# Norm and gate outputs transposed by SBUF-to-SBUF DMA in an eight-core hybrid decoder step

### Which function is being tuned?

```python
def rms_norm(x, g):
    xf = x.astype(jnp.float32)
    y = xf * lax.rsqrt(jnp.mean(xf * xf, axis=-1, keepdims=True) + EPS)
    return (y * g.astype(jnp.float32)).astype(x.dtype)

def trunk(x, ...):
    for i in range(DEPTH):                                  # 2
        h = rms_norm(x, norm_g[i, 0])
        if i % N_MIXERS == 0:
            m, vr = spatial_gate_mixer(h, ...)              # gelu(h @ w_in), layer_norm, causal mix over 128 tokens, @ w_out
        else:
            m, S = gla_mixer(h, ...)                        # gated linear attention
        x = x + rms_norm(m, norm_g[i, 1])
        h = rms_norm(x, norm_g[i, 2])
        x = x + rms_norm(swiglu(h, ffn_w13[i], ffn_w2[i]), norm_g[i, 3])

def gla_mixer(x, w_in, w_gate_up, b_gate, out_norm_g, w_out, s0):
    ...
    o, S = gla_chunk_scan(qh, kh, vh, gh, s0)
    o = rms_norm(o, out_norm_g).reshape(B, L, GLA_VALUE_DIM).astype(x.dtype)
    o = o * jax.nn.silu(g_out)
    return o @ w_out, S
```

### Which lines change?

In norm_in and og_transpose the eight 128-column blocks are no longer transposed on PE into a PSUM bank and multiplied by the norm weight on the way out of it. A transposing DMA from SBUF to SBUF, issued on SP, writes the transposed rows to their destination, and VectorE multiplies them there in place. The transfer has six semaphore keys in turn and is told to the scheduler as 262144 bytes.

```diff
+    flips = [0]
+
+    def flip(dst, view, np_):
+        flips[0] += 1
+        P.op(SP, lambda e: e.dma_start_transpose(out=dst, in_=rz(view)), [view], [dst], 0.06,
+             dma="fl%d" % (flips[0] % 6), nbytes=262144)
+
     def norm_in(T, gi):
...
         hr = Res("hb")
         act(part(hr, np_, 0, D), T.x, AF.Copy, scale=c(2, np_))
-        tb = Res("ps")
-        transposes([(PV(tb, 128, np_, kc * np_, bf=True), part(hr, np_, kc * 128, (kc + 1) * 128)) for kc in range(8)], np_)
-        tt(T.h, PV(tb, 128, 8 * np_, 0, bf=True, shape=np_), gT[:, GI[gi], :].unsqueeze(2).to_broadcast([128, 8, np_]),
+        flip(T.h, part(hr, np_, 0, D), np_)
+        tt(T.h, T.h, gT[:, GI[gi], :].unsqueeze(2).to_broadcast([128, 8, np_]),
            ALU.mult)
...
     def og_transpose(np_, og_, dst):
-        tb = Res("ps")
-        transposes([(PV(tb, 128, np_, kc * np_, bf=True), og_(kc * 128, (kc + 1) * 128)) for kc in range(8)], np_)
+        flip(dst, og_(0, D), np_)
+        d4 = dst.rearrange("p (a b) c -> p a b c", b=2)
         gsrc = gnT.unsqueeze(1).to_broadcast([128, 4, 2])
-        P.op(DVE, lambda e: e.tensor_tensor(
-            out=dst.rearrange("p (a b) c -> p a b c", b=2),
-            in0=rz(PV(tb, 128, 8 * np_, 0, bf=True)).rearrange("p (a b c) -> p a b c", b=2, c=np_),
-            in1=gsrc.unsqueeze(3).to_broadcast([128, 4, 2, np_]), op=ALU.mult),
-            [PV(tb, 128, 8 * np_, 0, bf=True), gnT], [dst], 0.16 + 8 * np_ * 0.00104)
+        P.op(DVE, lambda e: e.tensor_tensor(out=d4, in0=d4, in1=gsrc.unsqueeze(3).to_broadcast([128, 4, 2, np_]),
+                                            op=ALU.mult), [dst, gnT], [dst], 0.16 + 8 * np_ * 0.00104)
```

### What did one profiled run look like?

One profiled execution on the slowest core, in us unless ns is written; L12 is line 12 of the kernel. 1 busy time (PEld: TensorE's weight loads), 2 busy tenths in 40 slices (PEclk: granted clock), 3 DMA queues, 4 the chain that ended last, 5 costly groups with the idle time before them and its releaser, 6 DMA issues.

```text
span 1796.2 us, 27127 instructions; the slowest of 8 cores (1777.3 to 1796.2 us)
## 1 busy us (share of the span) xinstructions
PE 1703.5 (95%) x9719; PEld 836.7 (47%) x9719; DVE 707.4 (39%) x1190; ACT 604.8 (34%) x1072; POOL 232.8 (13%) x332
## 2 busy tenths in 40 slices
PE   2799999999989999999997999999998999999998
PEld 1345444444446654444443444444444556544443
DVE  1567441212326664222344664311143455511122
ACT  2433341112337663222234323311133567411110
POOL 2210120001112121000010201100012112100000
PEclk9899999999989999999998999999999999999999
DMA  9955155535090069666659962744606304853511
GB/s 190 139 84 75 25 76 78 71 50 81 1 146 8 1 100 154 135 124 133 167 140 186 149 101 36 106 71 68 94 16 95 58 1 63 143 78 49 81 47 49
DMA packets 144183, 155.73 MB, mean 87 GB/s; under 512 B 7394, under 2 KB 137044, under 8 KB 144052
## 3 DMA queue, kind: packets, MB, share of 16 engines
q0 software_dynamic: 116576, 111.47, 44.3%
q1 hardware_dynamic: 27476, 42.53, 8.1%
HBM read 246.89 MB, written 18.55 MB: 148 GB/s over the span
## 4 chain that ended last, share of the span: by engine, by line
PE 86%; DMA 9%; issue 2%; DVE 1%; POOL 1%; ACT 1%; SPq 0%; DVEq 0%; POOLq 0%; ACTq 0%
PE ps L566 83%; DMA t<-gla_w_in 3%; DMA t<-sg_w_in 3%; PE ps L580 2%; DMA sgvp<-t 1%; DMA sts<-t 1%; ACT t L508 1%; DMA t<-st_in 1%; PE ps L564 1%; POOL t L542 1%; DVE t L519 1%; DVE t L534 0%; POOL t L588 0%; SPq L588 0%; DMA t<-xp 0%
## 5 line engine op out<-in xcount | busy, mean ns | idle before, releaser
L566 PE MATMUL ps<-t,t 128*128 128x512 bf16 (+7 forms) x8887 | 1660.5, 344 | 46.6 <-DMA t<-gla_w_in 12.7
L566 PEld LDWEIGHTS ps<-t,t 128*128 128x128 bf16 (+4 forms) x8887 | 784.9, 99 | 881.3 <-issue 110.7
L508 ACT ACTIVATE t<-ps 128x512 bf16<-128x512 f32 (+6 forms) x609 | 363.4, 608 | 837.4 <-PE ps L566 790.9
L519 DVE TENSOR_TENSOR t<-t,ps 128x512 bf16<-128x512 bf16 x188 | 123.5, 657 | 447.8 <-PE ps L566 444.4
L534 DVE SCALAR_TENSOR_TENSOR t<-ps,t,t 128x512 bf16<-128x512 f32 (+5 forms) x216 | 166.8, 798 | 92.6 <-POOL t L542 67.2
L508 ACT ACTIVATE t<-t 128x1024 bf16<-128x1024 f32 (+1 forms) x148 | 114.2, 776 | 246.9 <-DVE t L534 118.9
L542 POOL TENSOR_TENSOR t<-t,t 128x1 f32<-128x1 f32 (+2 forms) x170 | 107.1, 632 | 660.5 <-DVE t L527 660.2
L519 DVE TENSOR_TENSOR t<-t,t 128x512 bf16<-128x512 bf16 (+8 forms) x212 | 159.4, 772 | 29.8 <-ACT t L508 22.3
L588 POOL DMA_DIRECT2D t<-ffn_w x72 | 63.4, 881 | 662.8 <-PE ps L566 641.6
L519 DVE TENSOR_TENSOR t<-ps,t 128x1024 bf16<-128x1024 bf16 (+2 forms) x84 | 89.7, 1074 | 145.3 <-PE ps L580 127.8
L527 DVE TENSOR_SCALAR t<-t 128x1 f32<-128x1 f32 (+2 forms) x170 | 25.2, 150 | 210.1 <-ACT t L508 209.4
(11 more groups left out here) (31 smaller groups left out, 110.7 us busy)
## 6 DMA issues: line engine op xcount, KB each, us to landing
t<-ffn_w POOLq DMA_DIRECT2D x56, 1024.0 KB, 12.8
t<-sg_w_in POOLq DMA_DIRECT2D x16, 1024.0 KB, 21.1
t<-gla_w_in POOLq DMA_DIRECT2D x12, 1024.0 KB, 17.9
t<-xp SPq DMA_DIRECT2D x16, 512.0 KB, 10.8
t<-sg_w_out POOLq DMA_DIRECT2D x8, 1024.0 KB, 16.7
t<-st_in SPq DMA_DIRECT2D x64, 128.0 KB, 3.3
sts<-t SPq DMA_DIRECT2D x64, 128.0 KB, 4.2
yp<-t SPq DMA_DIRECT2D x16, 512.0 KB, 2.8
```

The costliest lines, as they stand in the source:

```text
L508: return e.activation(out=rz(out), in_=rz(in_), func=func, scale=scale, **kw)
L519: return P.op(eng, lambda e: e.tensor_tensor(out=rz(out), in0=rz(a), in1=rz(b), op=op), [a, b], [out], cost, prio=prio)
L566: ins_ = e.matmul(o, rz(l), rz(r), start=a, stop=b)
```

### How fast was the old version?

| | |
|---|---|
| median of 3 runs | 1795.62 us (1791.27 to 1796.64) |
| profiled execution | 1797.74 us, span of its slowest core 1796.2 us |
| span of the cores | 1777.3 to 1796.2 us |
| granted TensorE clock | 0.982 to 0.986 |
| PE busy | 1703.5 us (95%) |
| DVE / ACT / POOL busy | 707.4 (39%) / 604.8 (34%) / 232.8 us (13%) |
| chain that ended last | PE 86%, DMA 9%, issue 2%, DVE 1%, POOL 1% |
| DMA | 155.73 MB in 144183 packets; queue q0 44.3%, q1 8.1% of 16 engines' span |

### What happened to the run time?

Slower: a run takes 2.9% more time than it did.

| | before | after |
|---|---|---|
| median | 1795.6 us (1791.27 to 1796.64) | 1869.12 us (1846.92 to 1960.99) |
| ratio | | 1.0293 (95% interval 1.0212 to 1.0374) |
| spans of the eight cores in the profiled execution | 1777.3 to 1796.2 us | 1789.1 to 1857.1 us |
| PE busy on the slowest core | 1703.5 us (95%) | 1689.1 us (91%) |
| DMA packets under 512 B | 7394 | 92034 |

What follows compares the result with a forecast made beforehand. The prediction took PE to bound the kernel, busy for 95% of the span. From 1796 us it took off 38 us of PE work and added 22 us of waits: 1780 us, range 1752 to 1880.

Steps and rivals of the forecast that it cites:

- work taken off PE: Norms and gated outputs: 85 groups of eight transpositions leave PE at 0.45 us each, 38 us saved.
- the multiply in place: On VectorE after each transfer: keeps its 1024 elements and broadcast operand and stays near 1.2 us.
- a transposing transfer lands about like a plain one: All 85 transfers: priced from plain ones landing in 2.8 to 4.2 us, so each turn gets 2 to 3 us longer.
- 22 us of waits: Added waits: 10 us at stage changes, 4 us at the start, 8 us at attention out-projections.
- each of the seven stage changes costs 1 to 2 us: FFN and gating stages: starting on the first four tiles hides longer turns except at seven stage changes, 10 us.
- the start costs 4 us: Kernel start, where PE already waits for the first norm and the queues are full: 4 us lost.
- sixteen output projections in attention cost 8 us: Two linear-attention stages: sixteen out-projections hang on a transposed gate output, 0.5 us each, 8 us.
- The way named to the other side: Out-projections and stage changes: transfers of 8 to 10 us behind weight loads, 80 to 115 us waits, about 1850 us; slower 0.43.

### Why the forecast of a gain was wrong

**The main cause.** The transpositions at the start and at the stage ends run beside weight loads on the same DMA engines, and then land in 12.9 us instead of 2.8 us (276 against 399 of them over eight cores), while the planned order of the engines has the next tile's work wait behind them. Four measurements show it. With only the 36 transpositions moved to DMA that meet almost no weight load, the kernel took 1769.3 us, 1.5% faster than before. With the other 49 moved, it took 1864.1 us, 3.6% slower. With the whole change but only about a quarter of the weight bytes behind the start it took 1758.3 us, against 1772.4 us for the kernel before with the same cut; the cut gave the kernel before 26 us and the changed kernel 95 us, by the ratios. And with all 85 moved and the program's list scheduler, which fixes every engine's order from estimated times, told both landings, 2.7 and 12.6 us, it took 1810.9 us, so about 37 of the 53 us arise only where the slow landing meets an order that was not planned for it.

**That work taken off PE (TensorE's matmuls) is time won, about 38 us for 85 groups of transpositions:** right. With few weight bytes the changed kernel gained 25.1 + 10.1 = 35 us behind the start on the kernel before with the same cut, for 76 groups (34 us at 0.45 us each), and the 36 undisturbed transpositions brought 27 us alone.

**That the multiply in place costs what it did out of PSUM:** right, 1.23 us.

**That a transposing transfer lands about like a plain one, so that each turn gets only some 2 to 3 us longer:** right for about 50 of the 85 on a core and wrong for about 35. The landings that it was taken from are medians over the whole kernel, and they hide two populations: the 512 KB stores with their median of 2.8 us took 16.3 us before the change when the weight queue was busy, and the 128 KB stores with theirs of 4.2 us took 1.8 us or 7.2 us. The landing that counts is that of the stretch where the new transfers stand. This is the step that failed: with it the prediction set 22 us of waits against the 38 us saved, where the start alone cost 20 us and the first stage change 9 us, and the sign came out wrong.

**That each of the seven stage changes costs 1 to 2 us:** wrong. The first cost about 9 us on the mean of six cores, PE being idle 5.7 us longer and losing 3.4 us to the lower clock. Two slow transpositions ran one behind the other there, 15.9 and 12.1 us, since VectorE's order held the second tile's norm behind the first tile's multiply. The order was planned for landings of 3.3 us, and of 6.4 us while a slab is in flight, which the prediction did not count; 12.9 us is twice that. With the scheduler told the measured landings the ratio fell from 1.0293 to 1.0087, and with few weight bytes the same unprepared order was no burden.

**That the start costs 4 us:** wrong, 20 us by PE's 200th weight load of 8951. The first seven transpositions of core 4 took 8 to 18 us each, two row buffers let at most two be under way, and the first stage has next to no other work for PE. With the nine norms of the start back on PE the kernel took 1817.2 us and the ratio was 1.0127 instead of 1.0293.

**That sixteen output projections in attention cost 8 us:** not seen as a loss. PE waited 6.1 us for that multiply on the slowest core, and across the attention stages the changed kernel made up time: from the 6300th to the 7300th weight load its mean lag fell from 26.1 to 6.3 us.

**The way named to the other side (8 to 10 us behind weight loads, the order planned for less, about 1850 us):** it met the time (53 us above 1796 by the ratio) and two of its parts, the slow landing beside weight loads and the order. Its small pieces are real, since packets under 512 B rose from 7394 to 92034, but with the weight queue idle they land in 2.8 us; and the loss stood at the start and the stage changes, not at the output projections. It was given 43% while the sum went by the medians. That the measured time lies between 1752 and 1880 us says little, since those bounds were drawn wide enough for both ways.

The Trainium skill says in Advanced Engine Details and Errata, X-Bar Transpose (TRN2), that "TRN2 transpose DMAs are as fast as regular DMAs". As landings go the traces come close to it, 2.8 us for 256 KB transposed beside 2.7 us for 512 KB stored, and 12.9 beside 12.7 us with the weight queue busy; as the store carries twice the bytes, and no run has a plain transfer of 256 KB, they do not show that both move bytes equally fast. The Trainium skill, DMA: Bandwidth & Descriptors, section Issuing engines are not separate DMA queues, has transfers of all issuing engines run on the same 16 DMA engines and interleave. The traces agree in that a transfer issued by SyncE takes three to six times as long while GpSimd's weight loads run.

What stays open: why the 36 undisturbed transpositions won 27 us and not 16, as only some 7 of these 11 us are traced (4 us less idle time of PE and 3 us of clock in the second attention stage); why the cores lie 38 to 51 us apart after the change even without a stretch at 0.8125; and by which rule the engines divide their time between the queues.

### What carries over to other kernels?

Price a new transfer by what the same queue's transfers take in the stretch where it will stand, split by whether the bulk loads are running, and never by their median over the kernel. Move work to DMA where the weight queue is idle and leave the rest: here 36 of 85 gained 1.5% and all 85 lost 2.9%. If a static order is planned from estimates, give it both landings: that alone brought the loss of all 85 from 2.9% to 0.9%. The chain at the first stage change also suggests keeping the instruction that waits for a transfer behind the small ones that start the next tile; no run tried that by itself.

### What did the runs show of the hardware?

- A transposition of 128x1024 bf16 from SBUF to SBUF landed in 2.8 us (median) with the weight queue idle, about as long as a plain 512 KB store to HBM (2.7 us), although it is moved in packets of under 512 B (their number rose by 84640 with the 85 transpositions).
- With weight loads running, transfers on the hardware queue took 12.9 us (transposition, 256 KB), 12.7 to 16.3 us (plain store, 512 KB) and 6.4 to 7.2 us (plain store, 128 KB), three to six times what each took with the weight queue idle.
- Where PE waited more, the granted clock of TensorE was lower as well: from 255 to 310 us it was 0.94 with PE busy for 46.2 us, and 1.00 before with 54.4 us. Over the whole span the six undisturbed cores had 0.973 to 0.984, against 0.982 to 0.986 before, and the kernel with 36 transpositions moved had 0.985 to 0.990.
